# Depthwise convolution as banded matmuls: eight phases of time by 16 channels instead of four by 32, placed through DRAM

### Which function is being tuned?

```python
def conformer_conv(h_glu, conv_w, conv_b, ln_g, ln_b):
    a, gate = jnp.split(h_glu, 2, axis=-1)          # 512 channels each
    h = a * jax.nn.sigmoid(gate)
    h = lax.conv_general_dilated(h, conv_w[:, None, :].astype(h.dtype), window_strides=(1,),
                                 padding=[(CONV_WIDTH - 1, 0)],   # CONV_WIDTH = 31
                                 dimension_numbers=('NWC', 'WIO', 'NWC'),
                                 feature_group_count=CONV_CH) + conv_b
    return jax.nn.silu(layernorm(h, ln_g, ln_b))

# second layer
h = rmsnorm(x, mix_norm[1])
h_glu, c_q, c_kv, k_rope_pre = jnp.split(h @ w_in_odd[0], odd_splits, axis=-1)
c_out = conformer_conv(h_glu, ...)
d_out = mla(c_q, c_kv, k_rope_pre, ...)             # latent attention
x = x + jnp.concatenate([c_out, d_out], axis=-1) @ w_out_odd[0]
x = x + swiglu(rmsnorm(x, ffn_norm[1]), ...)
```

### What does the change do?

Time is split into 8 phases by 16 channels: 32 groups with 5 banded blocks and 64 columns each, 10 weight blocks of 512 KB for a tile instead of 9. The input is stored into a DRAM scratch by one transfer; when it has landed, eight transfers load it, one for each phase. The result goes the same way, one store and eight loads. One more feed-forward step of each first-layer tile may carry a cast of second-layer weights.

```diff
-NPH = 4
-NCG = 16
-NOFF = 9
+NPH = 8
+CG = 128 // NPH
+NCG = 512 // CG
+NST8 = T // NPH
+NOFF = 5
 NCVB = NCG * NOFF * 128 // WBLK
-HISTB = 8
+MID_CV = [n for n in range(NCVB) if (n + 1) * (WBLK // 128) % (NCG // 4 * NOFF)]
+HISTB = 4
...
+    cin_d = nc.dram_tensor("conv_in", [128, 4, NPH, NST8], BF16, kind="Internal").ap()
+    cout_d = nc.dram_tensor("conv_out", [128, NCG, NST8], F32, kind="Internal").ap()
...
-        HG = big[:, 0:2048].rearrange("p (k f t) -> p k f t", f=NPH, t=128)
+        HG = big[:, 0:2048].rearrange("p (k f t) -> p k f t", f=NPH, t=NST8)
...
-                        pe.wait_ge(conv_in, 256 * (t + 1))
+                        pe.wait_ge(conv_in, 16 * NPH * (t + 1))
...
-                            i = mm(u.ps[:, gi * 128:(gi + 1) * 128], blk[:, c:c + 128], XB[:, g, HISTB - b:HISTB - b + 128], b == 0, b == NOFF - 1)
+                            i = mm(u.ps[:, gi * NST8:(gi + 1) * NST8], blk[:, c:c + 128], XB[:, g, HISTB - b:HISTB - b + NST8], b == 0, b == NOFF - 1)
...
                         for g in range(NCG):
-                            i = mm(u.ps[:, half * 128:half * 128 + 128], phase, mixT[:, lo + g // 4, g % 4 * 128:g % 4 * 128 + 128], g == 0, g == NCG - 1)
+                            k, at = divmod(g * NST8, T)
+                            i = mm(u.ps[:, half * NST8:(half + 1) * NST8], phase, mixT[:, lo + k, at:at + NST8], g == 0, g == NCG - 1)
...
-                    act.wait_ge(conv_out, 256 * (t + 1))
+                    act.wait_ge(conv_out, 16 * NPH * (t + 1))
...
-                for a in range(4):
-                    for f in range(NPH):
-                        pool.dma_start(out=XB[32 * f:32 * f + 32, a::4, HISTB:HISTB + 128],
-                                     in_=HG[32 * a:32 * a + 32, :, f, :]).then_inc(conv_in, 16)
+                pool.dma_start(out=cin_d, in_=HG).then_inc(conv_in_held, 16)
+                pool.wait_ge(conv_in_held, 16 * (t + 1))
+                by_phase = cin_d.rearrange("(a c) k f t -> f c k a t", c=CG)
+                for f in range(NPH):
+                    pool.dma_start(out=XB[CG * f:CG * f + CG, :, HISTB:HISTB + NST8].rearrange("p (k a) t -> p k a t", k=4),
+                                   in_=by_phase[f]).then_inc(conv_in, 16)
...
-                for a in range(4):
-                    for f in range(NPH):
-                        pool.dma_start(out=czT[32 * a:32 * a + 32, :, f, :],
-                                     in_=cvz[32 * f:32 * f + 32, a::4, :]).then_inc(conv_out, 16)
+                if t:
+                    pool.wait_ge(conv_out, 16 * NPH * t)
+                pool.dma_start(out=cout_d, in_=cvz).then_inc(conv_out_held, 16)
+                pool.wait_ge(conv_out_held, 16 * (t + 1))
+                by_channel = cout_d.rearrange("(f c) (k a) t -> a c k f t", c=CG, k=4)
+                for a in range(NPH):
+                    pool.dma_start(out=czT[CG * a:CG * a + CG, :, :, :], in_=by_channel[a]).then_inc(conv_out, 16)
...
-                if to_cast and 1 <= p < NT - 1 and ch % 2:
+                if to_cast and 1 <= p < NT - 1 and (ch % 2 or ch == 10):
```

More of the change, by code:

```diff
@@ L467, in mixer_blocks @@
         per = WBLK // 128
-        blocks += [(w, ("cv", b * per // (4 * NOFF)), ("cv", (b * per + per - 1) // (4 * NOFF))) for b in range(NCVB)]
+        blocks += [(w, ("cv", b * per // (NCG // 4 * NOFF)), ("cv", (b * per + per - 1) // (NCG // 4 * NOFF))) for b in range(NCVB)]
     return blocks + [(w, ("y", 2 * q), ("y", 2 * q + 1)) for q in range(4)]
@@ L657, in build_program @@
         Vc = cut([SEQ // 128, 512], BF16)
-        XB = cut([NCG, HISTB + 128], BF16)
+        XB = cut([NCG, HISTB + NST8], BF16)
         RC, RS = cut([T], F32), cut([T], F32)
@@ L668, in build_program @@
         rz = [rzz[:, i, :] for i in range(2)]
-        big = cut([2 * NCG * 128], BF16)
-        cvz = big.bitcast(F32).rearrange("p (a b) -> p a b", b=128)
-        HG = big[:, 0:2048].rearrange("p (k f t) -> p k f t", f=NPH, t=128)
+        big = cut([2 * NCG * NST8], BF16)
+        cvz = big.bitcast(F32).rearrange("p (a b) -> p a b", b=NST8)
+        HG = big[:, 0:2048].rearrange("p (k f t) -> p k f t", f=NPH, t=NST8)
         eacc = big[:, 0:2048].bitcast(F32).rearrange("p (a b) -> p a b", b=512)
         ehl = big[:, 2048:4096].rearrange("p (w a b) -> p w a b", a=2, b=512)
-        cm1, crs = cut([128], F32), cut([128], F32)
-        czT = hTm[:].rearrange("p a b -> p (a b)").bitcast(F32).rearrange("p (k f t) -> p k f t", f=NPH, t=128)
+        cm1, crs = cut([NST8], F32), cut([NST8], F32)
+        czT = hTm[:].rearrange("p a b -> p (a b)").bitcast(F32).rearrange("p (k f t) -> p k f t", f=NPH, t=NST8)
         wF_in = [semaphore("wF%d_loaded" % i) for i in range(NWF)]
@@ L728, in build_program @@
         conv_in = semaphore("conv_input_placed")
-        conv_used = sig("conv_block_used", NCVB - 1)
+        conv_in_held = semaphore("conv_input_in_dram")
+        conv_out_held = semaphore("conv_result_in_dram")
+        conv_used = sig("conv_block_used", len(MID_CV))
         hist = sig("conv_history", 1)
@@ L998, in layer1 @@
                     if k == 0:
-                        pe.wait_ge(conv_in, 256 * (t + 1))
+                        pe.wait_ge(conv_in, 16 * NPH * (t + 1))
                         pe.wait_ge(*hist.at(t))
-                    for gi in range(4):
-                        g = 4 * k + gi
+                    per = NCG // 4
+                    for gi in range(per):
+                        g = per * k + gi
                         for b in range(NOFF):
@@ L1007, in layer1 @@
                                 pe.wait_ge(*ready)
-                            i = mm(u.ps[:, gi * 128:(gi + 1) * 128], blk[:, c:c + 128], XB[:, g, HISTB - b:HISTB - b + 128], b == 0, b == NOFF - 1)
-                            if c == WBLK - 128 and n < NCVB - 1:
+                            i = mm(u.ps[:, gi * NST8:(gi + 1) * NST8], blk[:, c:c + 128], XB[:, g, HISTB - b:HISTB - b + NST8], b == 0, b == NOFF - 1)
+                            if c == WBLK - 128 and n in MID_CV:
                                 i.then_inc(conv_used.sem, 1)
-                            elif gi == 3 and b == NOFF - 1:
+                            elif gi == per - 1 and b == NOFF - 1:
                                 i.then_inc(u.fsem, 1)
@@ L1262, in layer1 @@
                     act.wait_ge(*U[s, "cv", k].empty)
-                    zq = cvz[:, 4 * k:4 * k + 4, :].rearrange("p a b -> p (a b)")
+                    zq = cvz[:, NCG // 4 * k:NCG // 4 * (k + 1), :].rearrange("p a b -> p (a b)")
                     a(mixT[:, 4 + k, :], zq, AF.Copy)
@@ L1587, in layer1 @@
                     dve.wait_ge(*u.full)
-                    tt(cvz[:, 4 * k:4 * k + 4, :], u.ps.rearrange("p (g t) -> p g t", t=128),
-                       col("convb", 4 * k, 4).unsqueeze(2).to_broadcast([128, 4, 128]), ALU.add).then_inc(u.dsem, 1)
+                    per = NCG // 4
+                    tt(cvz[:, per * k:per * (k + 1), :], u.ps.rearrange("p (g t) -> p g t", t=NST8),
+                       col("convb", per * k, per).unsqueeze(2).to_broadcast([128, per, NST8]), ALU.add).then_inc(u.dsem, 1)
                     if k == 3 and j < NTILE - 1:
-                        dve.tensor_copy(out=XB[:, :, 0:HISTB], in_=XB[:, :, 128:128 + HISTB]).then_inc(hist.sem, 1)
+                        dve.tensor_copy(out=XB[:, :, 0:HISTB], in_=XB[:, :, NST8:NST8 + HISTB]).then_inc(hist.sem, 1)
                 elif what == "cs":
@@ L1594, in layer1 @@
                     dve.wait_ge(*u.full)
-                    n = step(ts(cm1, u.ps[:, 0:128], 1.0 / 512, ALU.mult))
+                    n = step(ts(cm1, u.ps[:, 0:NST8], 1.0 / 512, ALU.mult))
                     dve.wait_ge(dve_step, n)
@@ L1598, in layer1 @@
                     dve.wait_ge(dve_step, n)
-                    stt(crs, u.ps[:, 128:256], 1.0 / 512, crs, ALU.mult, ALU.subtract).then_inc(u.dsem, 1)
-                    step(tt(cvz, cvz, cm1.unsqueeze(1).to_broadcast([128, NCG, 128]), ALU.subtract))
+                    stt(crs, u.ps[:, NST8:2 * NST8], 1.0 / 512, crs, ALU.mult, ALU.subtract).then_inc(u.dsem, 1)
+                    step(tt(cvz, cvz, cm1.unsqueeze(1).to_broadcast([128, NCG, NST8]), ALU.subtract))
                 elif what == "l2":
@@ L1603, in layer1 @@
                     dve.wait_ge(dve_step, n_step)
-                    tt(cvz, cvz, crs.unsqueeze(1).to_broadcast([128, NCG, 128]), ALU.mult).then_inc(cnorm.sem, 1)
+                    tt(cvz, cvz, crs.unsqueeze(1).to_broadcast([128, NCG, NST8]), ALU.mult).then_inc(cnorm.sem, 1)
             def masked_sum(s, hp, kb):
@@ L1617, in masked_sum @@
                     if hp == 0:
-                        dve.wait_ge(conv_out, 256 * (t + 1))
+                        dve.wait_ge(conv_out, 16 * NPH * (t + 1))
                     else:
@@ L1726, in wait_used @@
                 _, _, (what, k) = mixer_blocks(s)[b]
-                if what == "cv" and b - 10 < NCVB - 1:
```

(15 more changed lines are left out.)

### What did one profiled run look like?

One profiled execution on the slowest core, in us unless ns is written; L12 is line 12 of the kernel. 1 busy time (PEld: TensorE's weight loads), 2 busy tenths in 40 slices (PEclk: granted clock), 3 DMA queues, 4 the chain that ended last, 5 costly groups with the idle time before them and its releaser, 6 DMA issues.

```text
span 3245.8 us, 49850 instructions; the slowest of 8 cores (3223.1 to 3245.8 us)
## 1 busy us (share of the span) xinstructions
PE 3058.8 (94%) x15833; PEld 1399.4 (43%) x15833; DVE 1660.5 (51%) x2576; ACT 1332.6 (41%) x1945; POOL 326.4 (10%) x573
## 2 busy tenths in 40 slices
PE   4698899999999999999999999999999999999998
PEld 1243344444444444444445444453444544445343
DVE  4753463636456464545444554646645456463543
ACT  4452362525354352524333344435433344443521
POOL 1111000010000000001111011110111101111000
PEclk9799999999999999999999999999999999999999
DMA  9789888687778778447566384662756637456234
GB/s 223 171 211 210 254 179 249 165 220 209 190 217 189 234 183 236 142 159 232 179 209 206 110 270 134 195 208 84 240 179 195 218 113 257 145 181 217 72 111 156
DMA packets 171497, 612.55 MB, mean 189 GB/s; under 512 B 22976, under 2 KB 23232, under 8 KB 170432
## 3 DMA queue, kind: packets, MB, share of 16 engines
q1 hardware_dynamic: 126000, 443.13, 42.6%
q0 software_dynamic: 45248, 166.23, 21.8%
HBM read 592.49 MB, written 88.34 MB: 210 GB/s over the span
## 4 chain that ended last, share of the span: by engine, by line
PE 65%; DVE 12%; issue 8%; DMA 8%; ACT 6%; DVEq 1%; ACTq 0%; POOL 0%; SPq 0%; POOLq 0%
PE ps L793 65%; DVE sb_arena L1347 4%; ACT sb_arena L1119 2%; ACT L1119 2%; DMA sb_wF<-wffn 2%; DMA sb_wF<-wffnb 1%; DMA sb_wM<-wmix 1%; DVE sb_ssum L1347 1%; DMA wffnb<-sb_wF 1%; DMA sb_wM<-wmixb 1%; DVE sb_hTF L1355 1%; DVE sb_xr L1347 1%; ACT sb_sq L1119 1%; DVE sb_arena L1355 1%; DVE sb_mixT L1347 1%
## 5 line engine op out<-in xcount | busy, mean ns | idle before, releaser
L793 PE MATMUL ps<-sb_hTF,sb_wF 128*128 128x512 bf16 x5632 | 1247.0, 379 | 27.0 <-ACT sb_gb L1119 10.6
L793 PEld LDWEIGHTS ps<-sb_hTF,sb_wF 128*128 128x128 bf16 x5632 | 542.2, 98 | 688.5 <-issue 55.9
L793 PE MATMUL ps<-sb_act,sb_wF 128*128 128x512 bf16 x2816 | 641.1, 381 | 36.2 <-DMA sb_wF<-wffn 16.0
L1347 DVE TENSOR_TENSOR sb_act<-sb_gb,ps 128x512 bf16<-128x512 bf16 x352 | 241.1, 686 | 578.5 <-PE ps L793 388.8
L1119 ACT ACTIVATE sb_arena<-ps 128x512 bf16<-128x512 f32 (+4 forms) x584 | 389.6, 707 | 354.2 <-PE ps L793 308.5
L793 PE MATMUL ps<-sb_hTm,sb_wM 128*128 128x512 bf16 x1920 | 433.4, 383 | 21.3 <-DMA sb_wM<-wmix 9.4
L1347 DVE TENSOR_TENSOR sb_arena<-sb_arena 128x512 f32<-128x512 f32 (+12 forms) x430 | 359.5, 853 | 178.6 <-ACT sb_arena L1119 146.1
L793 PEld LDWEIGHTS ps<-sb_act,sb_wF 128*128 128x128 bf16 x2816 | 265.6, 98 | 372.8 <-issue 73.5
L1119 ACT ACTIVATE sb_gb<-ps 128x512 bf16<-128x512 f32 x352 | 206.7, 595 | 464.1 <-PE ps L793 456.7
L1119 ACT ACT_TABLE_LOAD x166 | 213.0, 1283 | 444.2 <-PE ps L793 423.4
L1347 DVE TENSOR_TENSOR sb_xr<-ps,sb_xr 128x512 f32<-128x512 f32 x240 | 161.6, 686 | 284.9 <-PE ps L793 268.7
(11 more groups left out here) (86 smaller groups left out, 1698.6 us busy)
## 6 DMA issues: line engine op xcount, KB each, us to landing
sb_wF<-wffnb SPq DMA_DIRECT2D x450, 512.0 KB, 4.2
sb_wM<-wmixb SPq DMA_DIRECT2D x280, 512.0 KB, 5.8
sb_wF<-wffnb SPq DMA_DIRECT2D x60, 384.0 KB, 3.5
sb_xn<-mid POOLq DMA_DIRECT2D x36, 512.0 KB, 14.8
sb_xn<-x POOLq DMA_DIRECT2D x32, 512.0 KB, 15.7
sb_xr<-x POOLq DMA_DIRECT2D x32, 512.0 KB, 11.9
mid<-sb_xr POOLq DMA_DIRECT2D x32, 512.0 KB, 5.2
sb_wF<-wffn POOLq DMA_DIRECT2D x30, 512.0 KB, 11.9
```

The costliest lines, as they stand in the source:

```text
L793: return pe.matmul(out, lhsT=lhsT, rhs=rhs, start=st, stop=sp, skip_group_check=True)
L1347: return dve.tensor_tensor(out=out, in0=in0, in1=in1, op=op)
```

### How fast was the old version?

| | before |
|---|---|
| time, median of 2 | 3242.38 us (3242.34 to 3242.43) |
| profiled execution: its own time, its span | 3247.34 us, 3245.8 us |
| TensorE matmul busy | 3058.8 us (94%) |
| VectorE, ScalarE, GpSimd busy | 1660.5, 1332.6, 326.4 us |
| granted TensorE clock, core 1 | 0.988 |
| chain that ended last | TensorE 65%, VectorE 12%, issue 8%, DMA 8%, ScalarE 6% |
| input placing, 128 issues of 32 KB | median 13.6 us from issue to landing |
| result placing, 128 issues of 64 KB | median 3.7 us from issue to landing |
| store of 512 KB, mid<-sb_xr | median 5.2 us from issue to landing |
| DMA share in 1872 to 1902 us (input placing) | 1.01 |
| DMA share in 1965 to 1981 us (result placing) | 0.74 |

### What was predicted before the run?

TensorE was taken to bound the second layer; 3.3 us saved a tile on convolution, less 1 to 2 us of waiting for the late result, was put at 20 us in all, giving 3222 us, range 3206 to 3258.

### What happened to the run time?

The kernel now needs 2.0% more time.

The kernel with eight phases took 3315.17 us in the median against 3247.56 us for the one with four; the ratio is 1.0199 with a 95% interval of 1.0178 to 1.022: clearly slower, though the interval leaves open on which side of 2%. (In some executions of either kernel the four cores of one die, or of both, show a lower granted clock and the time is longer; the medians contain these executions, the ratios leave them out on both sides.)

What follows compares the result with a forecast made beforehand.

Steps and rivals of the forecast that it cites:

- The convolution's own gain: Second-layer convolution: 160 matmuls of 64 columns in about 4.8 us replace 144 in 8.1; 3.3 us saved a tile, 26 in eight.
- The input just in time: Convolution input through DRAM: store landed by about 1886, loads between 1897 and 1902, convolution begins at 1902.09; no loss counted.
- The result 2 to 3 us late, of which TensorE feels 1 to 2: Placed result lands near 1983 or 1984; ScalarE waits 2 to 3 us before the last gate activations, TensorE 1 to 2.
- The sum: Second layer, eight tiles: net gain of 1 to 3 us a tile, 20 us in all less rounding, about 3222 us.
- The other side: Small pieces make both transfers 5 us or more late; each tile loses about 8, wins 3.3; 3280 us; over 2% slower: 0.05.

### Why was the prediction wrong?

**The main cause.** The eight-phase kernel is 2% slower because ScalarE gets late to the last gate activations in front of attention, for two reasons that add up in the same place. The normalized result, which now goes through DRAM, lands after ScalarE has asked for it (39.2 us of waiting in eight tiles, 4.9 a tile); and the four silus that read it take 9.47 us instead of 5.18, since with eight phases they write neighbours 16 B apart instead of 8. With only the old write stride put back, the kernel took 1.0061 of the four-phase time; with only the wait taken away (the silus read the result where it lies), 1.0061; with both, 0.9995, against 1.0199 for the change as it is. The same in us for the profiled executions, in the second layer alone, counted from the issue of the first transfer that places the convolution's input to the end:

| second layer, us | length | TensorE busy | TensorE's waits |
|---|---|---|---|
| four phases | 1770.2 | 1709.9 | 49.2 |
| eight phases | 1835.6 | 1704.6 | 120.7 |
| eight, the old write stride | 1792.2 | 1693.5 | 88.4 |
| eight, the silus do not wait | 1788.1 | 1692.8 | 85.4 |
| eight, both | 1770.9 | 1689.7 | 70.6 |

**The convolution's own gain: right.** The forecast was 3.3 us a tile, from the pace of 64-column matmuls elsewhere in the kernel. Measured: 30 ns a matmul, and a group that fell from 69.9 to 43.4 us, 3.3 us a tile.

**The input just in time: about right.** The input's store into DRAM was taken to land within 14 us, behind the backlog of the same queue; it took 18.2 us in the tile looked at (median 18.0), and the loads another 12. TensorE waited 10.7 us in all, 1.3 a tile, where none was in the sum.

**The result 2 to 3 us late, of which TensorE feels 1 to 2: the step that failed.** ScalarE waited 4.9 us a tile, and TensorE's waits for the gates and for what VectorE makes of them grew by 53.3 us in eight tiles, 6.7 a tile. The step was mis-sized in three terms. First, the transfers: forecast were 18 to 19 us from the normalized result to the landed copy; in the tile looked at they took 2003.80 - 1979.26 = 24.5 us, in the eight tiles 19.5 to 24.9, 21.9 in the mean. The store landed in 4.6 us, better than the 6 allowed, but GpSimd waits for it, issues eight loads over 5.4 us, and those landed after 5.6 to 14.2 us. The line that issues them, and its landing times, in that tile of the eight-phase kernel:

```profile
L1837 POOL DMA_DIRECT2D sb_hTm<-conv_out x8: 675/820/996, 1985.1 to 1989.5; - x8
...
DMA to landing us min/median/max: 5.6/9.4/14.2
```

From 1985.1 to 1997 us the core's DMA engines were busy all the time (share 1.00) and moved only 149 to 196 GB/s; three 512 KB loads of feed-forward weights issued in that stretch took 11.2 us in the median, against 4.7 over the whole execution. Whether the loads of the result were slow for their pieces of 256 B or for this company was not tested.

Second, and missing from the sum altogether, the consumer: the silus were carried over at their old length, although the change of NPH turns their output view from four to eight phases. This alone is as dear as the lateness: taken from the kernel without either, each of the two costs 1.0061 - 0.9995, 0.66%, about 21 us. Together they cost 2.04%, more than the 1.32% of the two added. Part of the difference is the clock: against the kernel without either, TensorE is busy 3.8 and 3.0 us more in the second layer with one of them, 14.9 us with both. Slack may be another part, since it absorbs a delay only once: before the change ScalarE still stood idle for 0.81 us in front of its last gate activation. What each part is worth was not measured.

```profile
1987.73 0.60 ACT L1119 ACTIVATE sb_gb<-ps 128x512 bf16<-128x512 f32 x1 [0.81 <-PE ps L793]
```

Third, the clock. While TensorE idled for 9.73 us its granted clock fell, and in the 4.8 us behind it was 0.50, so 8 matmuls took 3.59 us instead of 1.90. With both costs taken away, TensorE was busy 14.9 us less in the second layer, 12.2 of them in the feed-forward's down projection, to which these matmuls belong (380.5 against 368.3 us). These 14.9 us and 50.1 us of waiting are the whole of the 64.7 us between the second layers with and without the two costs.

The Trainium skill, "TensorE: Matmul & The Clock Gate", section "What's actually happening", says that the idle array runs at 1.2 GHz and a warm one at 2.4. The trace agrees: the granted clock was 0.50 behind the gap and 1.00 ahead of it.

**The sum.** A gain of 3.3 us and a loss of 1 to 2 us leave 1.3 to 2.3 us a tile, 10 to 18 in eight tiles, where the forecast took 20. This slip is small against the miss.

**The other side.** The prediction named as the strongest way to a loss that small pieces make both transfers late by 5 us and more, with 3280 us. Half of that is what happened: the result's lateness is one of the two causes, the input's is small. The time came out 35 us above that, and neither the silus nor the clock were in that text.

**Why nothing is won even without the two costs.** The forecast held shorter TensorE work to be worth its full time unless an operand comes late. With both costs taken away TensorE is busy 20.2 us less in the second layer than in the four-phase kernel, yet the layer is as long, since the waits there grow by 21.4 us: 9.2 us for the placed input, 5.7 us more for ScalarE's gates between the parts of the convolution (9.8 against 4.1), 4.6 us for feed-forward weights. With the input placed by direct transfers as well, its wait was gone, and the ratio was 0.9961 (0.9922 to 1.0001), which doesn't settle how much comes back.

### What carries over to other kernels?

When a diff renames a layout constant, follow it into every view that uses it: a reader or writer off the critical path can change its length through the stride alone, and here that cost as much as the transfers that the eye is drawn to. Where a late transfer and a longer instruction stand in the same queue in front of the same release, weigh them together: here they cost 2.04% together and 0.66% each alone. A stall of the matmul engine cost more than its length here, since behind 9.73 us of idling the engine ran at a granted clock of 0.50. A gain of 3 us a tile on the busiest engine is worth what the next waits leave of it, which the sum of its matmuls does not tell.

### What did the hardware show that was not expected?

In these runs ScalarE's time followed the distance between the elements that it writes. Four silus of 128x512 from f32 to bf16 took 2.91 us without a stride, 3.37 at 4 B, 5.18 at 8 B, 9.47 at 16 B and 9.07 at 32 B; written without a stride and read with one of 256 B they took 4.73 us.

The Trainium skill, "SBUF — State Buffer", section "Door 1: The DMA port swizzle", speaks of 16-byte cachelines, where each access that crosses to a new line pays. The flat end of the ladder, from 16 B on (9.47 and 9.07 us), agrees. By the same passage two hits in a line are enough for full bandwidth, and here the measurement differs and decides: at 8 B, two to a line, the silus took 1.8 times as long as without a stride.
